# Expert feed-forward in items of 64 rows, two at once on the two 64-column halves of TensorE

## The edit

The pairs are now placed in 48 items of 64 rows, and the items are cut into four tracks ("lanes") of 12 consecutive items. A turn handles two items at once: even turns those of lanes 0 and 1, odd turns those of lanes 2 and 3, so there are 24 turns. In a turn each gate-and-up matmul becomes two, one for each item, that write PSUM partitions 0 to 63 and 64 to 127; each has 64 stationary columns and 512 moving columns (256 of gate and 256 of up together), where before there were two of 256 moving columns. The down matmuls are split in the same way. Row transposes, hidden transposes, silu, product and copies keep their shapes, once for each turn. Each lane has one buffer of gate and up weights and one of down weights. Where an item has the same expert as the one before it in its lane, the index is pushed out of bounds, so that the gather is issued and moves nothing. GpSimd issues seven gathers for each turn: four of gate and up, two of down for the turn before, one of rows for the next turn. Stage 4's index tables are built for 48 items.

```diff
 NE = 16
 DE = 256
 
-NSLOT = (2 * NCOL + NE * 127) // 128
+IR = 64
+NITEM = (2 * NCOL + NE * (IR - 1)) // IR
+NLANE = 4
+NSTEP = NITEM // NLANE
+NTURN = NITEM // 2
 NBUF = 4
-TURNS = ((0, 0, 1),)
 (SBQ, SBK, SBV, NQ, KC, VC, KS, VS, KW, VW, NG, GQ, GK, GV, GA, GR, MQ) = (
...
-    c["iota"] = np.arange(128)[None, :] - 128.0
-    c["slot_lo"] = 128.0 * np.arange(NSLOT + 1)[None, :]
-    c["slot_id"] = 1.0 * np.arange(NSLOT)[None, :]
+    c["iota"] = np.arange(IR)[None, :] - 1.0 * IR
+    c["item_lo"] = 1.0 * IR * np.arange(NITEM + 1)[None, :]
+    c["item_id"] = 1.0 * np.arange(NITEM)[None, :]
+    c["inner"] = 4096.0 * (np.arange(NITEM)[None, :] % NSTEP != 0)
...
-                last = MM(bank(2)[:, 0:NSLOT], rowA[:, n, :], tokB[:, n, :], start=(n == 0), stop=(n == 2 * NTS - 1))
+                for h in range(2):
+                    last = MM(bank(2)[64 * h:64 * h + 64, 0:NTURN], rowA[:, n, :], by_lane(tokB[:, n, :])[:, :, h, :],
+                              start=(n == 0), stop=(n == 2 * NTS - 1), skip_group_check=True)
             last.then_inc(S4["ids_done"], 1)
 
...
             V.tensor_copy(posI, posc).then_inc(S4["B_ready"], 1)
 
-            chain(V.tensor_tensor(ecmp, csum[:, None, :].broadcast_to([128, NSLOT, NE]),
-                                  RC("slot_id")[:, :, None].broadcast_to([128, NSLOT, NE]), ALU.is_le))
-            chain(V.tensor_reduce(eslot, ecmp, AX.X, ALU.add))
-            chain(V.tensor_scalar(spare, eslot, NE - 0.5, 4096.0, ALU.is_gt, ALU.mult))
-            chain(V.tensor_scalar(eslot, eslot, 128.0, RC("row"), ALU.mult, ALU.add))
-            for at, s0, step in TURNS:
-                V.tensor_copy(slotI[:, at:NSLOT:step, 1], eslot[:, s0:s0 + NSLOT // step])
+            chain(V.tensor_tensor(ecmp, csum[:, None, :].broadcast_to([128, NITEM, NE]),
+                                  RC("item_id")[:, :, None].broadcast_to([128, NITEM, NE]), ALU.is_le))
+            chain(V.tensor_reduce(eitem, ecmp, AX.X, ALU.add))
+            chain(V.tensor_scalar(eitem, eitem, NE - 1.0, None, ALU.min))
+            V.memset(same[:, 0:1], 0.0)
+            chain(V.tensor_tensor(same[:, 1:NITEM], eitem[:, 1:NITEM], eitem[:, 0:NITEM - 1], ALU.is_equal))
+            chain(V.tensor_tensor(same, same, RC("inner"), ALU.mult))
+            chain(V.tensor_scalar(eitem, eitem, 128.0, RC("row"), ALU.mult, ALU.add))
+            for h in range(2):
+                V.tensor_tensor(turnI_v[:, :, :, 1 + h], by_lane(eitem)[:, :, h, :], by_lane(same)[:, :, h, :], ALU.add)
 
             dve.wait_ge(S4["ex2_out"], 1)
...
-        weu = [arena[:, spare_at + n * 2048:spare_at + n * 2048 + 2048].rearrange("p (k f) -> p k f", k=KD) for n in range(NBUF)]
+        lane_mem = [flatTT[:, 0:4096], flatTT[:, 4096:8192], arena[:, spare_at:spare_at + 4096], arena[:, spare_at + 4096:spare_at + 8192]]
+        wgu = [m.rearrange("p (m k f) -> p m k f", m=2, k=KD) for m in lane_mem]
         rowsT = [flatOT[:, n * D:n * D + D].rearrange("p (k r) -> p k r", k=KD) for n in range(2)]
...
-            dst = slots_d.rearrange("(s p) d -> p s d", p=128)
+            dst = slots_d.rearrange("(l s r) d -> l r s d", l=NLANE, r=IR)
             with sy.Fori(0, NQ5) as q:
-                for n, at in enumerate((q * 4, q * 4 + 1, q * 4 + 2, q * 4 + 3)):
+                for n in range(NBUF):
                     sy.wait_ge(S5["o_ready5"], q * 4 + (n + 1))
-                    sy.dma_start(dst[:, bass.ds(at, 1), :], orows[n % 2][:, None, :]).then_inc(o_out[n % 2], 16)
+                    for h in range(2):
+                        sy.dma_start(dst[2 * (n % 2) + h][:, bass.ds(q * 2 + n // 2, 1), :],
+                                     orows[n % 2][64 * h:64 * h + 64, None, :]).then_inc(o_out[n % 2], 16)
             for t in range(NTS):
                 sy.wait_ge(S5["row_done"], 2 * (t + 1))
...
-            def slot(q, n, first=False):
-                if not first:
-                    wait(S5["up_done"], q * 4 + (n - 3))
-                    wait(dn_in[n], q * 16)
-                G.tensor_copy(idx5[n][:, None, :], slotI[:, bass.ds(q * 4 + n, 1), :]).then_inc(S5["idx_set"], 1)
+            def rows(q, n):
+                G.tensor_copy(idx5[n][:, None, :], turnI[:, bass.ds(q * 4 + n, 1), :]).then_inc(S5["idx_set"], 1)
                 wait(S5["idx_set"], q * 4 + (n + 1))
-                gather(rows_g[n], xm_d, idx5[n][:, 0:1], rows_in[n], NCOL - 1)
-                gather(weg[n].rearrange("p k f -> p (k f)"), eg_d, idx5[n][:, 1:2], gu_in[n], NE * 128 - 1)
-                gather(weu[n].rearrange("p k f -> p (k f)"), eu_d, idx5[n][:, 1:2], gu_in[n], NE * 128 - 1)
-                if not first:
-                    wait(S5["dn_done"], q * 4 + (n - 3))
-                gather(wed[n].rearrange("p a d -> p (a d)"), ed_d, idx5[n][:, 1:2], dn_in[n], NE * 128 - 1)
-
+                gather(rows_g[n], xm_d, idx5[n][:, 0:1], rows_in[n])
+
+            def weights(n, h, down):
+                lane = 2 * (n % 2) + h
+                i = idx5[n][:, 1 + h:2 + h]
+                if down:
+                    gather(wed[lane].rearrange("p a d -> p (a d)"), ed_d, i, dn_in[lane], NE * 128 - 1)
+                    return
+                for m, src in enumerate((eg_d, eu_d)):
+                    gather(wgu[lane][:, m].rearrange("p k f -> p (k f)"), src, i, gu_in[lane], NE * 128 - 1)
+
+            def turn(q, n, t=None):
+                if t is None or t >= 2:
+                    wait(S5["up_done"], q * 4 + (n - 1))
+                for h in range(2):
+                    weights(n, h, False)
+                if t is None or t >= 3:
+                    wait(S5["dn_done"], q * 4 + (n - 2))
+                if t is None or t >= 1:
+                    for h in range(2):
+                        weights((n - 1) % 4, h, True)
+                if t is None or t < NTURN - 1:
+                    rows(q + (n + 1) // 4, (n + 1) % 4)
+
+            rows(0, 0)
             for n in range(NBUF):
-                slot(0, n, True)
-            with pool.Fori(1, NQ5) as q:
+                turn(0, n, n)
+            with pool.Fori(1, NQ5 - 1) as q:
                 for n in range(NBUF):
-                    slot(q, n)
+                    turn(q, n)
+            for n in range(NBUF):
+                turn(NQ5 - 1, n, NTURN - 4 + n)
+            wait(S5["dn_done"], NTURN - 2)
+            for h in range(2):
+                weights(3, h, True)
...
             def up(s, q, n, first=False):
                 wait(S5["xT_ready5"], s + 1)
-                wait(gu_in[n], q * 32 + 32)
+                for h in range(2):
+                    wait(gu_in[2 * (n % 2) + h], (q * 2 + n // 2) * 32 + 32)
                 if not first:
                     wait(S5["hid_ready"], s - 1)
-                for m, w in enumerate((weg, weu)):
-                    for k in range(KD):
-                        last = MM(bank(n % 2)[:, m * DE:m * DE + DE], rowsT[n % 2][:, k, :], w[n][:, k, :],
-                                  start=(k == 0), stop=(k == KD - 1))
+                for k in range(KD):
+                    for h in range(2):
+                        last = MM(bank(n % 2)[64 * h:64 * h + 64, :], rowsT[n % 2][:, k, 64 * h:64 * h + 64],
+                                  wgu[2 * (n % 2) + h][:, :, k, :], start=(k == 0), stop=(k == KD - 1), skip_group_check=True)
                 last.then_inc(S5["up_done"], 1)
...
             def down(s, q, n, first=False):
-                wait(dn_in[n], q * 16 + 16)
+                for h in range(2):
+                    wait(dn_in[2 * (n % 2) + h], (q * 2 + n // 2) * 16 + 16)
                 wait(S5["hT_ready5"], s + 1)
                 if not first:
                     wait(S5["o_ready5"], s)
                 for half in range(2):
                     for a in range(2):
-                        last = MM(bank(6 + half), hidT[n % 2][:, a, :], wed[n][:, a, half * 512:half * 512 + 512],
-                                  start=(a == 0), stop=(a == 1))
+                        for h in range(2):
+                            last = MM(bank(6 + half)[64 * h:64 * h + 64, :], hidT[n % 2][:, a, 64 * h:64 * h + 64],
+                                      wed[2 * (n % 2) + h][:, a, half * 512:half * 512 + 512],
+                                      start=(a == 0), stop=(a == 1), skip_group_check=True)
                 last.then_inc(S5["dn_done"], 1)
```

More of the change, by code:

```diff
@@ L200, in build @@
         xm_d = nc.dram_tensor("normed_rows", [NCOL, D], F32).ap()
-        slots_d = nc.dram_tensor("slot_rows", [NSLOT * 128, D], F32).ap()
+        slots_d = nc.dram_tensor("item_rows", [NITEM * IR, D], F32).ap()
         c_early, c_late = consts_at["negones"][0], consts_at["onehot8"][0]
@@ L2263, in build @@
         a4 += 2 * NTS
-        slotI = arena[:, a4:a4 + 2 * NSLOT].bitcast(I32).rearrange("p (s n) -> p s n", n=2)
-        a4 += 2 * NSLOT
+        turnI = arena[:, a4:a4 + 3 * NTURN].bitcast(I32).rearrange("p (s n) -> p s n", n=3)
```

(67 more changed lines are left out.)

## The program it belongs to

```python
D_MODEL = 1024; N_GROUPS = 4; E_PER_GROUP = 4; TOP_IN_GROUP = 2; D_EXPERT = 256
def hmoe(h, lp):
    ...
    top_p, top_i = lax.top_k(jax.nn.softmax(le, axis=-1), TOP_IN_GROUP)
    top_p = top_p / jnp.sum(top_p, axis=-1, keepdims=True)
    eid = g_idx[:, None] * E_PER_GROUP + top_i
    comb = jnp.sum(jax.nn.one_hot(eid, N_EXPERTS, dtype=jnp.float32) * (g_w * top_p)[..., None], axis=1)
    hid = jax.nn.silu(jnp.einsum('td,edf->tef', t, lp['w_eg'])) * jnp.einsum('td,edf->tef', t, lp['w_eu'])
    out = jnp.einsum('tef,efd->td', hid * comb.astype(hid.dtype)[..., None], lp['w_ed'])
    return out.reshape(b, l, d)
```

## Baseline

| what | value |
|---|---|
| time, median of 3 (lowest to highest) | 2193.3 us (2185.49 to 2194.99) |
| the profiled execution's own time | 2188.89 us |
| its span in the profile | 2187.1 us |
| PE busy (TensorE matmul) | 1929.6 us (88%) |
| POOL busy (GpSimd) | 442.9 us (20%) |
| mean DMA rate over the span | 138 GB/s |
| first to last start of a gate or up matmul (L2669) | 1764.0 to 2128.5 us |

### One profiled run, no edit

How to read it: one execution, slowest core, us unless ns; L and a number is a source line. 1 busy time by engine, 2 the same in 40 slices (tenths; PEclk the granted TensorE clock), 3 DMA queues, 4 the chain that set the end, 5 groups by cost and what they waited for, 6 DMA issues and landing times. The chain is left out here.

```text
span 2187.1 us, 26022 instructions
## 1 busy us (share of the span) xinstructions
PE 1929.6 (88%) x9870; PEld 1336.4 (61%) x9870; DVE 847.9 (39%) x1452; ACT 550.5 (25%) x1177; POOL 442.9 (20%) x536
## 2 busy tenths in 40 slices
PE   5899999967998996858999998999999579999991
PEld 2355555544656775337988787878544367777770
DVE  1433333332356665746666565522111511111114
ACT  2122322224565553522122121211000001111110
POOL 0000000002263440101133332311000043333313
PEclk9999999977998998988999999999999689999996
DMA  8110110002122112826455555534211099998116
GB/s 301 37 42 26 33 46 26 17 13 59 39 77 74 63 59 110 279 93 212 145 195 190 195 196 184 181 113 143 85 57 58 11 369 402 360 360 315 45 49 251
DMA packets 140998, 301.35 MB, mean 138 GB/s; under 512 B 28439, under 2 KB 92608, under 8 KB 127401
## 3 DMA queue, kind: packets, MB, share of 16 engines
q0 software_dynamic: 43840, 197.23, 24.4%
q1 hardware_dynamic: 97066, 102.85, 14.8%
HBM read 294.88 MB, written 36.59 MB: 152 GB/s over the span
## 5 line engine op out<-in xcount | busy, mean ns | idle before, releaser
L821 PE MATMUL PS<-arena,OT 128*128 128x492 f32 x640 | 280.0, 585 | 7.5 <-ACT small L506 7.5
L2095 PE MATMUL PS<-rows_high,gate_high 128*128 128x344 f32 x768 | 263.1, 343 | 15.6 <-DVE rows_low L2217 15.6
L2097 PE MATMUL PS<-rows_high,gate_low 128*128 128x344 f32 x768 | 249.4, 325 | 0.0
L2096 PE MATMUL PS<-rows_low,gate_high 128*128 128x344 f32 x768 | 249.4, 325 | 0.0
L821 PEld LDWEIGHTS PS<-arena,OT 128*128 128x128 f32 x640 | 118.9, 192 | 133.0 <-issue 120.9
L2095 PEld LDWEIGHTS PS<-rows_high,gate_high 128*128 128x128 f32 x768 | 148.5, 193 | 45.2 <-issue 39.1
L2096 PEld LDWEIGHTS PS<-rows_low,gate_high 128*128 128x128 f32 x768 | 148.1, 193 | 2.0
L2097 PEld LDWEIGHTS PS<-rows_high,gate_low 128*128 128x128 f32 x768 | 148.0, 193 | 0.0
L2766 DVE TENSOR_TENSOR small<-small,PS 128x256 f32<-128x256 f32 x32 | 13.5, 421 | 300.7 <-ACT small L2724 300.7
L2143 ACT ACTIVATE small<-PS 128x344 f32<-128x344 f32 x96 | 43.9, 457 | 337.3 <-PE PS L2101 337.3
L2036 POOL DMA_INDIRECT TT<-in_cache_sb_k,page_rows x64 | 61.4, 959 | 325.5 <-DVE TT L2188 278.2
(11 more groups left out here) (526 smaller groups left out, 3148.1 us busy)
## 6 DMA issues: line engine op xcount, KB each, us to landing
gate<-in_w_in SPq DMA_DIRECT2D x32, 512.0 KB, 5.8
slot_rows<-small SPq DMA_DIRECT2D x32, 512.0 KB, 3.5
arena<-in_w_in SPq DMA_DIRECT2D x5, 1968.0 KB, 19.2
OT<-in_x_prompt SPq DMA_DIRECT2D x8, 512.0 KB, 4.7
hT_scratch<-OT SPq DMA_DIRECT2D x8, 512.0 KB, 3.8
small<-in_w_branch SPq DMA_DIRECT2D x32, 128.0 KB, 7.4
arena_last<-in_x_prompt SPq DMA_DIRECT2D x8, 512.0 KB
normed_rows<-arena_last SPq DMA_DIRECT2D x8, 512.0 KB, 2.7
```

The costliest lines, as they stand in the source:

```text
L821: last = MM(bank(PBANK[c])[0:R, 0:CH], hTs[:, j, 0:R], W1[:, j, c * CH:(c + 1) * CH], start=(j == 0), stop=(j == KD - 1))
L2095: MM(G, H[:, k, :], hTh[:, k, cols], start=(k == 0), stop=False)
L2096: MM(G, H[:, k, :], hTl[:, k, cols], start=False, stop=False)
L2097: MM(G, L[:, k, :], hTh[:, k, cols], start=False, stop=(k == KD - 1))
```

## Measured

Run time went down by 3.6%.

The changed kernel takes 2111.14 us (median of 4, 2108.47 to 2126.33), the kernel before 2191.04 us (median of 4, 2185.49 to 2194.99). The ratio is 0.9641, with a 95% interval of 0.9613 to 0.9669. The profiled executions have spans of 2187.1 and 2108.6 us, 78.5 us apart.

A forecast was written before the change was run, and what follows sets the result against it. TensorE was taken to bound the expert stage. 2193 - 94 (8 turns fewer) + 5 (first weights) + 13 (stalls) + 2 (tables) gave about 2119 us, put at 2122 for GpSimd and TensorE delaying each other; range 2100 to 2165.

The forecast's parts named there:

- gross gain: Expert stage: 8 turns of 11.7 us freed, 94 us, all on the path that sets the end.
- The price of a slot: Expert stage: 52 PE records a slot at 225 ns each, so 11.7 us a slot, 375 us for 32 slots.
- That such pairs overlap: Matmuls of two column halves run side by side, 0.49 against 0.85 us; rival: 512-column pairs do not, about 2345 us (slower 0.07).
- The price of a turn: Expert stage: a turn costs what a slot costs, 11.7 us, if the two column halves run side by side.
- The first turn's second pair of weights: Start of the expert stage: 4 MB of gate and up needed instead of 2, about 5 us more at 364 GB/s.
- the sum: Whole kernel: 2193 - 94 + 5 + 13 + 2, about 2119 us, before GpSimd and TensorE delaying each other raised it to 2122.
- Stalls: Expert stage: where both lanes change expert, weights, rows and results share the time before the next use; 10 to 15 us.
- GpSimd: Expert stage: seven gathers and the index copy take 11.2 us a turn, just under TensorE's 11.7, so each delays the other.
- Larger index tables: Index tables, larger after the change: add about 2 us.

## Looking back

### Why the prediction was right

The forecast was 2122 us, in a range of 2100 to 2165; the kernel takes 2111.14 us.

**The main cause.** The expert stage runs 24 turns of two 64-row items instead of 32 slots of 128 rows, and a turn costs almost what a slot cost: 11.79 against 11.63 us. It does so because two matmuls that follow each other and write different halves of the 128 PSUM partitions, each with 64 stationary columns, run side by side on TensorE. With gate and up issued for one item after the other, and nothing else changed, a turn took 16.98 us and the kernel 2240.66 us, slower than before the change. The same 32 slots with their matmuls split into halves took 2196.52 us against 2193.09 (ratio 1.0016, 0.9987 to 1.0045), so the halves gain nothing unless they lower the number of units. 8 units fewer at 11.63 us are a gross gain of 93.1 us; 94 had been forecast.

**The price of a slot was right by luck.** It had been put at 11.7 us, as 52 matmul and transpose records, 12 of them transposes, of 225 ns each. The timeline shows 50, with 10 transposes, and the 225 ns came from the 111 records that touch one window of 25 us, little more than two slots long; another such window has 115. With 50 records of 225 ns a slot would be 11.3 us and the gain 90. The timeline's own step from slot to slot, 11.63 us, needs no count.

**That such pairs overlap** was read from stage 2 of the kernel before, where eight records of alternating halves took 0.66 us against 1.02 for as many columns at full width, or 0.49 against 0.85 without the last record's tail. That reading carried over to 512-column moving operands with different weights: 32 records pass in 7.05 us. The Trainium skill, "TensorE: Matmul & The Clock Gate", section "Measured speedup vs the span model", has such overlap for small column tiles: a speedup of 2.38 times for three of 32 columns. This trace agrees in kind, with 13.7 / 7.05 = 1.9 times for two of 64.

**The price of a turn** had been set equal to a slot's. It is 0.16 us more, 3.8 us in 24 turns. The kernel before, with its gate, up and down matmuls split into two halves and nothing else, shows the same: 11.83 us a slot instead of 11.63. The part of the turn that shows it most is the pair of hidden transposes behind the gate and up matmuls, whose median rises from 276 to 336 ns. Small, but missing from the sum.

**The first turn's second pair of weights** was put at 5 us; it was 4.9 (12.20 against 7.33 us from the row transposes to the first gate matmul). With no weights moved for the second item of any turn, and the gathers still issued, the stretch was 7.38 us: the cost is the bytes.

**Stalls: right in size within a factor of two, wrong in place.** 10 to 15 us were forecast (13 in the sum), spread over the turns in which both lanes of a pair change expert; a lane is one of the four tracks of items, with one weight buffer. About 7.5 us came, nearly all in the first four turns. DMA runs at 408 to 422 GB/s from the first gate matmul on, and moves 28 MB from 1748 to 1820 us, over twice the 12.6 MB that fill the four lanes once. The one large wait, 5.49 us, is of the forecast kind: the fourth turn waits for the second gathers of its two lanes, issued from 1785.72 us, while DMA still works off earlier ones. After it the granted clock was at its lower level (0.50, 1.2 GHz) up to 1810 us, so that its gate and up took 8.96 us instead of 7.05. With no weights moved for the second items this wait was gone. Later only one wait of 0.47 us for weights is left. The step that failed is the contention expected in the rest of the stage: with the kept weights DMA was only partly busy there (0.54 to 0.91 in windows of 25 us; 0.75 from 1965 to 1990 us, at 246 GB/s). With weights fetched for every item that holds rows, this changed: DMA was busy 0.99 of the stage, TensorE waited 45 us for weights instead of 17.8, and the kernel took 2163.97 us.

**GpSimd** was said to be almost as busy as TensorE, 11.2 us of 11.7 a turn, and 3 us were added for it. The sum was wrong in itself: seven gathers of 0.99 + 0.30 us are 9.0 us, and the index copy with the wait behind it (0.2 and 0.8 us) adds less than 1. In the changed kernel a turn of seven gathers takes it 9.45 us, and it then waits 2.3 us for TensorE. It delays nothing once the stage is under way.

**Larger index tables** were to cost 2 us. Instead the expert stage starts 3.0 us earlier. This step had the wrong sign. The matmuls that write the tables were split into halves as well, and the group fell from 7.89 to 4.04 us. Issued one half after the other it took 7.48 us. Weight loads are in flight for 3.9 of the 4.04 us, so they most likely set the pace; no run shows this by itself. VectorE's stretch ahead of that group grew by only 0.3 us (13.92 against 13.66 us from the matmul group before it), since its row comparison shrank from 2304 to 1152 elements a partition (2.56 to 1.36 us) while others grew.

**Not in the sum:** gathering the results back ends 1.4 us later, measured from the last down (46.1 against 44.6 us). No run tells its cause.

Put together from the two traces: -93.1 + 3.8 + 7.5 + 4.9 - 3.0 + 1.4 = -78.5 us. The forecast was 11 us high: the tables (5 us), the stalls (about 5.5) and GpSimd (3) were put 13.5 us too high, 5 us of small costs were left out and the gain was put 1 us too large. The other 3.5 us are not in the kernel's stages: the median of before is 2191.04 us instead of the 2193.3 from which the sum began, and the medians are 79.9 us apart where the two spans are 78.5.

### What to carry to other kernels

Where float32 matmuls have few rows to work on, two of 64 stationary columns on different PSUM halves can take the place of one of 128, at almost no cost in time, if they alternate in TensorE's order; the same matmuls, first all of one half and then all of the other, lose most of it (5.2 us a turn of the 6.7 that overlap saves). Pairing then pays in so far as it lowers the number of units (here 64-row items waste less padding than 128-row slots, 24 turns for 32 slots), and only if the bytes for both operands keep pace: here the kept weights are what allow it. Count the bytes of the first units by themselves; that is where the waiting was. And read the price of a unit as the step between two of its starts in the timeline, not as a count of records times a mean.

### What the runs showed of the hardware that was not expected

- **Weight loads overlap too.** In the matmuls that write the routing tables, at a granted clock of 0.50 (1.2 GHz), 72 loads of 64 columns, 227 ns each (median), passed in 4.04 us when they alternated between halves, 56 ns apart, and in 7.48 us, 104 ns apart, when they did not. In the alternating order the starts of the loads come in pairs, 7 ns apart, a pair every 107 ns; one half after the other, a single load starts every 107 ns. All of them use all 128 rows. The Trainium skill, "TensorE: Matmul & The Clock Gate", section "The mechanism", says that a weight load overlaps with matmuls in flight only where the row group differs. Here the rows are the same and only the column half differs, and the alternating order is nearly twice as fast; for this case the measurement decides.
- **TensorE looks ahead to the other half.** With gate and up issued first all of one item, then all of the other, the two items should pass in 32 x 0.43 = 13.7 us. They took 12.24 us, and at the switch seven weight loads came in three steps of 0.43 us instead of seven. The starts of the matmul records come in four pairs there (1904.23 and 1904.24, 1904.66 and 1904.72, 1905.09 and 1905.15, 1905.52 and 1905.58 us). So the first four records of the second item, which are two matmuls, ran beside the last four of the first. The records don't name the half that they write, so this is inferred from their spacing. The Trainium skill, "TensorE: Matmul & The Clock Gate", section "The mechanism", says that matmuls start and end strictly in program order; if the inference holds, that is not so between column halves here, as three of the second item's records start before the first item's last.
- **Halves cost 0.2 us a unit.** The kernel before with split matmuls took 11.83 us a slot instead of 11.63, though the columns are the same. Over 32 slots it is too little for the time to show (ratio 1.0016, 0.9987 to 1.0045).
